# Another form of the second RMSNorm, and another order of the first loads, in a hybrid decoder layer

**Profiler page.** One profiled execution on the slowest core, in us unless ns is written; L12 is line 12 of the kernel. 1 busy time (PEld: TensorE's weight loads), 2 busy tenths in 40 slices (PEclk: granted clock), 3 DMA queues, 4 the chain that ended last, 5 costly groups with the idle time before them and its releaser, 6 DMA issues.

```text
span 1451.2 us, 23404 instructions
## 1 busy us (share of the span) xinstructions
PE 1394.7 (96%) x8667; PEld 1155.1 (80%) x8667; DVE 848.3 (58%) x1430; ACT 535.6 (37%) x1003; POOL 327.1 (23%) x368
## 2 busy tenths in 40 slices
PE   7898999989999999999989999999999999999998
PEld 6766877767677777777767666667999999999998
DVE  5468768754657775759557565435354554445542
ACT  6553232314545663542224240322342333223321
POOL 2456725333422433355100000000120000000000
PEclk9999999999999999999999999999999999999999
DMA  7537744344234542446166565862432332123301
GB/s 258 154 119 218 240 145 161 120 132 138 81 116 160 168 163 73 153 159 236 59 200 235 171 230 183 309 199 96 153 132 88 117 117 82 64 88 117 117 30 60
DMA packets 115634, 211.99 MB, mean 146 GB/s; under 512 B 12665, under 2 KB 45722, under 8 KB 115522
## 3 DMA queue, kind: packets, MB, share of 16 engines
q1 hardware_dynamic: 115378, 210.50, 43.9%
q10 hardware_dynamic: 144, 0.01, 0.0%
HBM read 184.00 MB, written 26.46 MB: 145 GB/s over the span
## 4 chain that ended last, share of the span: by engine, by line
PE 65%; DVE 5%; ACT 3%; issue 2%; DMA 1%; SPq 0%; POOL 0%; ACTq 0%; DVEq 0%; POOLq 0%
PE ps L85 18%; PE ps L87 18%; PE ps L86 17%; PE ps L2582 2%; PE ps L1505 2%; PE ps L1468 2%; PE ps L1287 1%; DVE uw_l L2063 1%; ACT uw_h L2059 1%; PE ps L1489 1%; PE ps L2570 0%; PE ps L2661 0%; PE ps L2024 0%; DVE sd L2348 0%; PE ps L1696 0%
## 5 line engine op out<-in xcount | busy, mean ns | idle before, releaser
L85 PE MATMUL ps<-uh,dh 128*128 128x512 f32 (+2 forms) x768 | 251.7, 328 | 7.0 <-DVE xt L2222 5.7
L87 PE MATMUL ps<-uh,dl 128*128 128x512 f32 (+2 forms) x768 | 247.0, 322 | 0.0
L86 PE MATMUL ps<-ul,dh 128*128 128x512 f32 (+2 forms) x768 | 246.7, 321 | 0.0
L2359 POOL TENSOR_TENSOR kr<-kr,qb 128x512 f32<-128x512 f32 x128 | 174.7, 1380 | 107.6 <-DMA kr<-in_cache_k 102.9
L2222 DVE TENSOR_TENSOR xt<-xt,ps 128x256 f32<-128x256 f32 (+2 forms) x192 | 97.5, 512 | 169.0 <-PE ps L87 168.5
L85 PEld LDWEIGHTS ps<-uh,dh 128*128 128x128 f32 x768 | 145.5, 189 | 27.5 <-DVE xt L2222 9.7
L87 PEld LDWEIGHTS ps<-uh,dl 128*128 128x128 f32 x768 | 145.6, 190 | 11.9
L86 PEld LDWEIGHTS ps<-ul,dh 128*128 128x128 f32 x768 | 145.9, 190 | 10.2
L2074 ACT ACTIVATE dh<-raw_dn 128x1024 fp32r<-128x1024 f32 x64 | 67.1, 1048 | 227.0 <-PE ps L87 226.3
L2059 ACT ACTIVATE uw_h<-raw_up 128x1024 fp32r<-128x1024 f32 x80 | 84.5, 1056 | 169.3 <-PE ps L87 169.2
L85 PE MATMUL ps<-x2hB,uw_h 128*128 128x264 f32 (+1 forms) x512 | 145.2, 284 | 0.7 <-DVE x2lB L2186 0.7
(11 more groups left out here) (323 smaller groups left out, 2870.8 us busy)
## 6 DMA issues: line engine op xcount, KB each, us to landing
kr<-in_cache_k SPq DMA_DIRECT2D x128, 256.0 KB, 3.3
raw_up<-in_w_up_units SPq DMA_DIRECT2D x64, 512.0 KB, 3.6
raw_dn<-in_w_down SPq DMA_DIRECT2D x64, 512.0 KB, 4.6
vr<-in_cache_v SPq DMA_DIRECT2D x128, 256.0 KB, 3.4
raw<-in_w_in_units SPq DMA_DIRECT2D x24, 512.0 KB, 5.3
raw_up<-in_w_out_units SPq DMA_DIRECT2D x16, 512.0 KB, 3.7
xin<-in_x_prompt SPq DMA_DIRECT2D x8, 512.0 KB, 5.5
xt_scratch<-xts SPq DMA_DIRECT2D x8, 512.0 KB, 5.8
```

The costliest lines, as they stand in the source:

```text
L85: pe.matmul(out, lh, rh, start=first and n == 0, stop=False)
L86: pe.matmul(out, lh, rl, start=False, stop=False)
L87: ins = pe.matmul(out, ll, rh, start=False, stop=last and n == len(ks) - 1)
L2359: pool.tensor_tensor(k[:, :], k[:, :], qb[v // PAGES][:, :], ALU.mult).then_inc(k_multiplied, 1)
```

**Starting point.**

- time, median of 3 runs: 1454.04 us (1453.05 to 1457.84)
- the profiled execution: time, span: 1453.05 us, 1451.2 us
- granted TensorE clock, mean: 0.986
- busy: TensorE matmuls: 1394.7 us (96%)
- busy: VectorE, ScalarE, GpSimd: 848.3, 535.6, 327.1 us
- share of TensorE in the chain that ended last: 65%
- DMA, mean over the span: 146 GB/s

**Computes.**

```python
def rmsnorm(x, g):
    xf = x.astype(jnp.float32)
    r = lax.rsqrt(jnp.mean(xf * xf, axis=-1, keepdims=True) + EPS)
    return (xf * r).astype(x.dtype) * g
...
def hybrid_layer(x, p, gla_fn, attn_fn, lambda_init):
    h = rmsnorm(x, p['norm_mix_g'])
    z = jnp.einsum('btd,de->bte', h, p['w_in'])
    ...                                   # gated linear attention and differential attention: mix
    x = x + jnp.einsum('bte,ed->btd', mix, p['w_out'])
    h2 = rmsnorm(x, p['norm_ffn_g'])
    u = jnp.square(jax.nn.relu(jnp.einsum('btd,df->btf', h2, p['w_up'])))
    x = x + jnp.einsum('btf,fd->btd', u, p['w_down'])
```

**Modification.** Three things are changed. (1) The load of the norm gains `gcol` goes from ScalarE's queue, where it was the first instruction, to SyncE's queue, behind the first token tile and two half slabs. (2) The load of half slab 3 goes behind the ten small constant loads and behind the wait for all of them; before, it stood ahead of them. (3) In the second RMSNorm the sum of squares, made with tokens on the partitions (one column for each 128 tokens), rooted by GpSimd (`pow`) and spread by diagonal matrices and a second product with ones, is replaced: one product with ones puts the sums on all partitions, ScalarE takes `Ln` and `Exp(-0.5 x)`, and VectorE makes one Newton step in four passes over all tokens of the part.

```diff
@@ -337,10 +337,10 @@
         tokens(0)
         weights(0)
         weights(1)
+        sp.dma_start(gcol[:, :], a["norm_cols"]).then_inc(gcol_in, 16)
         tokens(1)
         weights(2)
         tokens(2)
-        weights(3)
         sp.dma_start(m["bgk"][:, :], a["b_gk_cols"]).then_inc(loaded, 16)
         sp.dma_start(gains[:, :], a["vectors"].partition_broadcast(P)).then_inc(loaded, 16)
         for i in range(2):
@@ -351,6 +351,7 @@
         sp.dma_start(lowraw[:, :, :], a["w_low_unit"].rearrange("p (k c) -> p k c", c=P)[:, :, 0:16])\
             .then_inc(loaded, 16)
         sp.wait_ge(loaded, 160)
+        weights(3)
         r = 4
         for g in range(len(GROUPS)):
             if g + 3 <= NTILE:
@@ -576,8 +577,6 @@
                 act.wait_ge(tq_out[x % 2], 16 * (x // 2 - 2))
             act.activation(tq[:, x % 2, :], ps[:, bank_of(START["gg"] + x), :], ACT.Tanh, scale=m["hr"][:, x:x + 1]).then_inc(gate_soft, 1)
 
-
-        act.dma_start(gcol[:, :], a["norm_cols"]).then_inc(gcol_in, 16)
         squares(0)
         split_high(0)
         split_high(1)
@@ -1484,7 +1483,7 @@
                 if part:
                     pe.wait_ge(p_copied, UNITS)
             if part and n == NORM_UNIT and j == 1:
-                pe.wait_ge(sem("rb2_made"), 1)
+                pe.wait_ge(sem("norm_step"), 1)
             for kb in range(4 * j, min(4 * j + 4, blocks(n))):
                 ins = pe.transpose(ps[:, 6, (kb % 4) * P:(kb % 4 + 1) * P], p0[:, n % 2, kb * P:(kb + 1) * P],
                                    m["ident"][:, :])
@@ -1751,14 +1750,7 @@
     up_high, up_low, dn_high, dn_low = sem("up_high"), sem("up_low"), sem("dn_high"), sem("dn_low")
     out_ready, up_ready, down_ready = sem("out_ready"), sem("up_ready"), sem("down_ready")
     x2_made, x2_high, x2_low, sq_made, sq_added = (sem(x) for x in ("x2_made", "x2_high", "x2_low", "sq_made", "sq_added"))
-
-    norm_product, norm_scaled, norm_rooted, rb2_made = sem("norm_product"), sem("norm_scaled"), sem("norm_rooted"), sem("rb2_made")
-
-    norm_tiles = [(slice(t * P, (t + 1) * P), slice(t * P, (t + 1) * P)) for t in range(4)]
-    if part:
-        norm_tiles.append((slice(N - P, N), slice(HALF, N)))
-    NTL = len(norm_tiles)
-    nv, nr = nx[:, 0:NTL], ny[:, 0:NTL]
+    norm_summed, norm_step, rb2_made = sem("norm_summed"), sem("norm_step"), sem("rb2_made")
     v_made, u_high, u_low, added = (sem(x) for x in ("v_made", "u_high", "u_low", "added"))
     y_turned, y_copied = sem("y_turned"), sem("y_copied")
 
@@ -1950,16 +1942,9 @@
                 pe.wait_ge(sem("p_copied"), UNITS + 2 * NORM_UNIT + 1)
             else:
                 pe.wait_ge(y_copied, 4)
-            for t in range(NTL):
-                ins = pe.matmul(ps[:, norm_bank(0), t:t + 1], acc[:, norm_tiles[t][0]], m["ones"][:, 0:1], start=True, stop=True)
-            ins.then_inc(norm_product, 1)
-
-        def spread():
-
-            pe.wait_ge(norm_scaled, 2 * part + 2)
             for p in range(NP):
-                ins = pe.matmul(ps[:, norm_bank(p), 0:spans[p][1]], m["ones"][:, :], nt[:, tokens(p)], start=True, stop=True)
-            ins.then_inc(norm_product, 1)
+                ins = pe.matmul(ps[:, norm_bank(p), 0:spans[p][1]], m["ones"][:, :], acc[:, tokens(p)], start=True, stop=True)
+            ins.then_inc(norm_summed, 1)
 
         def up(g, x, tick):
             t = KT + FT * g + x
@@ -1973,8 +1958,6 @@
                             pe.wait_ge(x2_low, KT * part + k + 1)
                         ins = split_matmuls(pe, ps[:, bank("up", g, x, p), 0:spans[p][1]], weights(t),
                                             lambda k: (x2h[:, k, tokens(p)], x2l[:, k, tokens(p)]), [k], k == 0, k == KT - 1)
-                        if g == 0 and x == 1 and (p, k) == (NP - 1, 4 // NP):
-                            spread()
                     if i == 2 // NP - 1:
                         ins.then_inc(up_ready, 1)
                     beside(tick + (p if NP == 2 else i))
@@ -2110,10 +2093,11 @@
                 beside(tick + 2 * x)
                 if g == 0 and x == 0:
                     split_high(act, t + 2)
-                    act.wait_ge(norm_product, 2 * part + 2)
-                    for p in range(NP):
-                        ins = act.activation(rb2[:, tokens(p)], ps[:, norm_bank(p), 0:spans[p][1]], ACT.Copy)
-                    ins.then_inc(rb2_made, 1)
+                    n0 = 5 * part
+                    act.wait_ge(norm_step, n0 + 1)
+                    act.activation(ny[:, ALL], nx[:, ALL], ACT.Ln).then_inc(sem("norm_log"), 1)
+                    act.wait_ge(sem("norm_log"), 2 * part + 1)
+                    act.activation(ny[:, ALL], ny[:, ALL], ACT.Exp, scale=-0.5).then_inc(sem("norm_log"), 1)
                 if x + 1 < FT and more and t > KT:
                     split_high(act, t + 2)
                 for p in range(NP):
@@ -2139,7 +2123,7 @@
             pool.wait_ge(sq_made, KT * part + u + 1)
             if u == 0:
                 if part:
-                    pool.wait_ge(norm_product, 1)
+                    pool.wait_ge(norm_summed, 1)
                     pool.wait_ge(u_low, UP0)
                 pool.tensor_copy(acc[:, ALL], sqt[:, 0, ALL]).then_inc(sq_added, 1)
             else:
@@ -2147,9 +2131,6 @@
                 pool.tensor_tensor(acc[:, ALL], acc[:, ALL], sqt[:, u % 2, ALL], ALU.add).then_inc(sq_added, 1)
         for tick in range(2 * KT, FEED_TICKS):
             beside(tick)
-            if tick == 2 * KT:
-                pool.wait_ge(norm_scaled, 2 * part + 1)
-                pool.tensor_tensor(nr, nv, m["half"][:, :].to_broadcast([P, NTL]), ALU.pow).then_inc(norm_rooted, 1)
 
     def vector(dve, beside):
         def down_low(g, x):
@@ -2159,14 +2140,20 @@
 
         def norm():
 
-            dve.wait_ge(norm_product, 2 * part + 1)
-            dve.tensor_scalar(nv, ps[:, norm_bank(0), 0:NTL], 1.0 / D_MODEL, EPS, ALU.mult, ALU.add).then_inc(norm_scaled, 1)
+            st = Steps(dve, norm_step)
+            st.n = 5 * part
+            dve.wait_ge(norm_summed, part + 1)
+            for p in range(NP):
+                ins = dve.tensor_scalar(nx[:, tokens(p)], ps[:, norm_bank(p), 0:spans[p][1]], 1.0 / D_MODEL, EPS, ALU.mult, ALU.add)
+            st.note(ins)
             split_low(dve, KT + 2)
-            dve.wait_ge(norm_rooted, part + 1)
-            for t in range(NTL):
-                c = norm_tiles[t][1]
-                ins = dve.tensor_scalar(nt[:, c], m["ident"][:, P - (c.stop - c.start):P], nr[:, t:t + 1], None, ALU.mult)
-            ins.then_inc(norm_scaled, 1)
+            dve.wait_ge(sem("norm_log"), 2 * part + 2)
+            st.then(dve.tensor_tensor(nt[:, ALL], ny[:, ALL], ny[:, ALL], ALU.mult))
+            st.then(dve.tensor_tensor(nt[:, ALL], nt[:, ALL], nx[:, ALL], ALU.mult))
+            st.then(dve.tensor_scalar(nt[:, ALL], nt[:, ALL], -0.5, 1.5, ALU.mult, ALU.add))
+            st.note(dve.tensor_tensor(rb2[:, ALL], ny[:, ALL], nt[:, ALL], ALU.mult))
+            st.wait()
+            dve.sem_inc(rb2_made, 1)
 
         for u in range(KT):
             before_tile(u, beside)
@@ -2197,8 +2184,6 @@
                 for p in range(NP):
                     i = up_no(g, x, p)
                     dve.wait_ge(up_ready, i + 1)
-                    if g == 0 and x == 0 and p == 0:
-                        dve.wait_ge(rb2_made, part + 1)
                     if i >= 2:
                         dve.wait_ge(u_low, i - 1)
                     dve.scalar_tensor_tensor(vt[:, i % 2, 0:spans[p][1]], ps[:, bank("up", g, x, p), 0:spans[p][1]], 0.0,

```

**Outcome.**

| | before | after |
|---|---|---|
| time, median of 7 runs | 1456.91 us (1453.05 to 1460.54) | 1465.18 us (1460.68 to 1467.03) |
| profiled execution: time, span | 1453.05, 1451.2 us | 1468.35, 1465.8 us |
| granted TensorE clock of the profiled execution, mean | 0.986 | 0.980 |

A forecast was written before the change was run, and what follows sets the result against it. TensorE, busy 96% of the span, was taken as the bound, so only its waits or saved work count. Start 0.5, norm part 1 1.2 and part 0 0.3 sum to +2.0 us on 1454.04: 1456.0 us, range 1452.8 to 1459.8.

The forecast's parts named there:

- Norm, part 1: Second norm, last 520 tokens: first read ends near 1083.9 instead of 1082.2, saved spread gains little; +1.2 us.
- Norm, part 0: Second norm, first 512 tokens: attention steps fill TensorE, and the saved spread about pays for the later factor; +0.3 us.
- The start: First loads: gcol about 0.6 us late, half slab 3's low part at about 18; +0.8 less 0.3 us, counted as 0.5.
- the estimate of that wait's end: Start: SyncE comes through the wait for the constants at 12, instead of 17.10, with the constants issued earlier.
- The gain from the next token tile: Start: the next token tile is loaded earlier than 17.10, which gives some 0.3 us back.
- strongest way to the other side: Start and both norm parts: exposed table loads, delayed weight splits, half slab 3 two microseconds later; 1460 us; slower 0.26.

**Why the prediction was wrong.**

The prediction was 1456.0 us, +2.0 us, and most likely no change; measured were +8.3 and +7.4 us in two series, ratios 1.0054 and 1.0050: slower, outside the range of 1452.8 to 1459.8. Of the 9.2 us between forecast and result, 2.9 us are the base: the forecast was reckoned from 1454.04 us, the median of three runs, and seven runs gave 1456.91. The direction of each term was right, and two of its three sizes were far too small.

The main cause of the outcome is that TensorE, busy for 96% of the span, is made to stop, and for longer than forecast, by two things. One is the new norm: its factor, by which the first feed-forward product is multiplied as it is read out of PSUM, comes later, and TensorE waits for it, directly or through an attention copy. With the new norm alone, and the loads as before, the kernel took 1458.05 us against 1455.63 us, ratio 1.0029 (1.0015 to 1.0042). The other is the new order of the first loads: the norm gains gcol come late on SyncE's queue, and half slab 3 of the input weights comes late behind the wait for the ten constants. With these two loads moved and the norm as before, the ratio was 1.0041 (1.0025 to 1.0056). Both are clear of no change; as the intervals overlap, which of them is the larger is not settled.

**Norm, part 1, the feed-forward on the last 520 tokens (predicted +1.2 us): the mechanism and nearly the size were right.** The chain of an Ln load behind the split of the weights, an Exp load and four passes of VectorE came as forecast: from the start of the split to the first read of PSUM it took 7.85 us instead of 6.61. TensorE waited 1.88 us for the bank, and got back about 0.9 us by the second sum product that is no longer needed, so +1.0 us. With copies in place of Ln and Exp, and so no table loads, that bank wait vanished. Not in the forecast is what came next: the first down product waited 1.6 to 1.8 us for its weights in four of the five profiles with this norm, against 0.55 to 1.37 us in five with the old one. The Trainium skill, ScalarE: Activation LUTs, "What ACT_TABLE_LOAD costs", gives 1,283 ns for a load and about 1,380 ns for a drain beside it; the trace agrees with the first (1.28 us) and shows no drain (in part 0 Ln ends at 516.48 and the next load starts at 516.50 us). The Trainium skill, ScalarE: Activation LUTs, "Table sets: the hidden batching unit", lets Ln and Exp share one load through a common set; here each of them brought a load of its own.

**Norm, part 0, the feed-forward on the first 512 tokens (predicted +0.3 us): this step failed.** It said that attention steps fill TensorE while the factor is late, and that the saved product about pays for the rest. The bank wait was small indeed (0.4 us). But ScalarE works in order: the first read ended 7.36 us after its split instead of 5.70, its squares, casts and weight splits for the next group all moved back, and the copy of the attention weights, which TensorE needs for its next attention product, stood behind them, 6.0 us after the first square in both traces. TensorE's wait for that copy grew from 1.3 to 3.4 us. At the end of it the clock fell to 1.2 GHz, for 3.4 us in four profiles and 6.8 us in one. In all five profiles with this norm and its tables there is such a stretch between 522 and 535 us, in none of the six profiles without it. It costs an estimated half of its length, 1.7 us or more, at this place: in these traces matmuls of 512 columns start 0.43 us apart at 1.2 GHz and 0.23 us apart at 2.4 GHz. With bank wait 0.4, longer copy wait 2.1, clock 1.7 and about 1 us saved by the dropped product, part 0 lost about 3.2 us, ten times the forecast; compared instruction by instruction with the kernel before, TensorE lost 3.3 us there with the new norm alone. That the stretches add up over the whole kernel is not shown: with the new norm alone the mean granted clock of the timed runs was that of before, 0.9862.

**The start (predicted +0.5 us): the causes were right, and both were undersized.** gcol was to come 0.6 us late, by the landing of the half slab ahead of it; it came 1.5 us late, at 8.54 instead of 7.06 us. Half slab 3 was to be split at about 18 us, by a wait for the constants that ends at 12; the wait ended at 14.53, 3.9 us after the last constant had been issued, the split at 20.53, and the first product stood still for 1.9 us. The step that failed is the estimate of that wait's end. It was given without a working; the 2.0 us by which SyncE went on after its last constant in the trace of before (15.08 to 17.10 us) would put it at 12.6, and the order after has 3.9. From 13 us on the transfers had run out (2 GB/s from 13 to 14 us), so next to nothing was loaded for the last 1.5 us in which SyncE stood in it. With half slab 3 issued behind the constants but ahead of that wait, and gcol and the norm as before, the kernel was as fast as before (0.9988, 0.9973 to 1.0003), and the first product waited 0.67 us, where it waited 2.66 with the half slab behind the wait: so it is for the larger part the wait that makes it late. Of a lag of 3.6 us at the end of TensorE's wait, 2.1 us were left at 40 us. The gain from the next token tile (0.3 us) cannot be told apart from this.

For gcol, the Trainium skill, DMA: Bandwidth & Descriptors, "Queues, rings and completion order", has each DMA engine take packets in turn from the queues that have work, and a queue's own descriptors in order. The trace agrees: the same 8 KB landed 3.5 us after its issue on ScalarE's otherwise empty queue, and 6.2 us after it behind the half slabs on SyncE's.

The prediction's own strongest way to the other side had two of these steps, ScalarE's next splits pushed back by the factor and half slab 3 two microseconds later; it put them at 1460 us and a slower kernel at a chance of 0.26.

**The clock, and what is left.** The prediction had no term for the clock, and this is what no sum of waits would have shown. In the second series the whole change ran at a mean granted clock of 0.9843 against 0.9860, some 2.5 us more at half speed over the span, and both loads alone ran at 0.9841 against 0.9862. Stretches at 1.2 GHz come at several places of either kernel, so only the one behind the norm of part 0, and the fall to 1.2 GHz behind the wait for half slab 3 (in four of the five profiles where that wait was 1.9 us or longer), are tied to the change by the traces. Even the second does not always show in the mean: with half slab 3 alone moved, the profile has that fall, and the mean clock of the runs was 0.9860 against 0.9862. Where the others come from stays open. The three places together are some 6.3 us (1.0, 3.2 and 2.1) of the 7.4 to 8.3. About 0.5 us more lies outside the span: the time of a run exceeded its span by 1.76 to 1.88 us in every run with the old norm, and by 1.89 to 3.4 us in every one with the new norm, with copies in place of Ln and Exp too. No row shows why.

**What to carry to other kernels.**

A factor that is needed late is not free because the matmul engine has other work: follow the in-order engine that is held up by it, and look for what that engine would have made next for the matmuls. When a load goes behind a wait, it pays the landing of everything that the wait covers, so issue it ahead of the wait even if it stands behind the same transfers. And a stop of TensorE of two or three microseconds can cost more than its length, since the clock may fall right behind it.

**What was not expected of the hardware.**

TensorE fell from 2.4 to 1.2 GHz, for 3.4 or 6.8 us, at the end of some of its waits and not of others: behind the norm of part 0 (3.4 us of wait) in five profiles of five, in the first product (1.9 to 2.7 us) in four of five, behind the 1.9 us wait in part 1 in only one of five, and at a wait of 2.1 to 2.4 us near 38 to 40 us, which also the kernel before has, in one of five. The gap between the last issue of ten small loads and the end of the wait for them was 2.0 us in one order and 3.9 us in another, where they stood right behind 3 MB of large loads. And the time of one kernel varies with the granted clock from run to run: the mean clock of the kernel before lay between 0.983 and 0.991, and each 0.001 less is, by an estimate from its span, 1.45 us more.
